# Recurrent gate products: four 64 by 64 tiles of the array in place of one block-diagonal 128 by 128 matrix

**Trace summary.** How to read it: one execution, slowest core, us unless ns; L and a number is a source line. 1 busy time by engine, 2 the same in 40 slices (tenths; PEclk the granted TensorE clock), 3 DMA queues, 4 the chain that set the end, 5 groups by cost and what they waited for, 6 DMA issues and landing times.

```text
span 1714.2 us, 20811 instructions
## 1 busy us (share of the span) xinstructions
PE 1636.8 (95%) x7914; PEld 1159.7 (68%) x7914; DVE 1398.9 (82%) x1324; ACT 1103.3 (64%) x855; POOL 172.6 (10%) x125
## 2 busy tenths in 40 slices
PE   4999989999999589999999999999999999999996
PEld 1788988888887456666666666666666666666664
DVE  3589999874344679899889898998898989989987
ACT  5255565535123467777777777777778777777775
POOL 2001101000000000120210101201101101012010
PEclk9999999999999789999999999999999999999998
DMA  9832211223243699999999999999999999999994
GB/s 379 330 111 78 67 38 50 74 75 89 85 131 129 270 342 373 388 371 378 384 371 381 383 374 391 365 383 387 368 382 378 380 390 368 377 389 371 376 384 151
DMA packets 142614, 492.59 MB, mean 287 GB/s; under 512 B 11306, under 2 KB 23754, under 8 KB 139505
## 3 DMA queue, kind: packets, MB, share of 16 engines
q1 hardware_dynamic: 137280, 475.75, 73.8%
q0 software_dynamic: 3824, 11.09, 2.9%
q10 hardware_dynamic: 1472, 5.25, 0.8%
HBM read 478.91 MB, written 13.16 MB: 287 GB/s over the span
## 4 chain that ended last, share of the span: by engine, by line
PE 80%; DMA 1%; DVE 1%; ACT 1%; another core or an unknown queue 0%; issue 0%; POOLq 0%; POOL 0%; DVEq 0%; ACTq 0%
PE ps L2004 61%; PE ps L1817 13%; PE ps L1878 2%; PE ps L1930 1%; PE ps L1983 1%; DMA xn_dram<-ring 1%; PE ps L1916 1%; PE ps L1977 0%; DMA ya<-xn_dram,idx_t 0%; DVE ring L1636 0%; PE ps L1751 0%; PE ps L1830 0%; DMA ring<-in_w_out 0%; DVE ring L1182 0%
## 5 line engine op out<-in xcount | busy, mean ns | idle before, releaser
L1556 DVE TENSOR_TENSOR ring_lo<-ring,w_hi 128x2048 fp32r<-128x2048 f32 x384 | 872.1, 2288 | 109.8 <-ACT w_hi L990 109.8
L990 ACT ACTIVATE w_hi<-ring 128x2048 fp32r<-128x2048 f32 x384 | 735.0, 1919 | 258.8 <-PE ps L2004 258.6
L2004 PE MATMUL ps<-w_hi,xe_hi 128*80 128x512 f32 x1024 | 402.9, 393 | 2.1 <-DVE xe_lo L1619 2.1
L2004 PE MATMUL ps<-ring_lo,xe_hi 128*80 128x512 f32 x1024 | 402.2, 393 | 0.0
L2004 PE MATMUL ps<-w_hi,xe_lo 128*80 128x512 f32 x1024 | 400.5, 391 | 0.0
L2004 PEld LDWEIGHTS ps<-w_hi,xe_hi 128*80 128x80 f32 x1024 | 151.6, 148 | 86.2 <-issue 2.7
L2004 PEld LDWEIGHTS ps<-w_hi,xe_lo 128*80 128x80 f32 x1024 | 151.6, 148 | 84.3 <-issue 0.4
L2004 PEld LDWEIGHTS ps<-ring_lo,xe_hi 128*80 128x80 f32 x1024 | 151.7, 148 | 81.1 <-issue 0.4
L2004 PE MATMUL ps<-w_hi,h_hi 128*80 128x512 f32 x512 | 203.1, 397 | 0.0
L2004 PE MATMUL ps<-ring_lo,h_hi 128*80 128x512 f32 x512 | 201.1, 393 | 0.0
L2004 PE MATMUL ps<-w_hi,h_lo 128*80 128x512 f32 x512 | 201.1, 393 | 0.0
(11 more groups left out here) (285 smaller groups left out, 1950.5 us busy)
## 6 DMA issues: line engine op xcount, KB each, us to landing
ring<-in_w_e SPq DMA_DIRECT2D x192, 2048.0 KB, 9.1
ring<-in_w_mod SPq DMA_DIRECT2D x24, 1024.0 KB, 14.8
ring<-in_w_in SPq DMA_DIRECT2D x12, 1024.0 KB, 5.2
ring<-in_w_in SPq DMA_DIRECT2D x16, 512.0 KB, 3.7
xr<-in_x_sample SPq DMA_DIRECT2D x8, 512.0 KB, 5.4
ring<-in_w_rnn_out SPq DMA_DIRECT2D x8, 512.0 KB, 3.8
ring<-in_w_conv_out SPq DMA_DIRECT2D x8, 512.0 KB, 3.8
ring<-in_w_out SPq DMA_DIRECT2D x8, 512.0 KB, 4.3
```

The source lines that it names most:

```text
L990: eng.activation(w_hi[m % 2][:, 2 * half:2 * half + 2, :], chunk(m)[:, 2 * half:2 * half + 2, :], ACT.Copy).then_inc(unit_hi, 1)
L1556: eng.tensor_tensor(w_lo(m)[:, 2 * half:2 * half + 2, :], w, w_hi[m % 2][:, 2 * half:2 * half + 2, :].bitcast(F32), ALU.subtract)\
L2004: ins = eng.matmul(ps[0:CAP, bank + b, :], x[:, k0 + kk, :], w[:, kk, 512 * b:512 * b + 512], start=first and kk == 0 and n == 0, stop=las ...
```

**Starting point.**

| what | value |
|---|---|
| time, median of 3 runs | 1715.84 us (1715.75 to 1717.59) |
| profiled execution | span 1714.2 us |
| TensorE matmul (PE) busy | 1636.8 us, 95% |
| VectorE (DVE) busy | 1398.9 us, 82% |
| ScalarE (ACT) busy | 1103.3 us, 64% |
| gate products, line 1751 | 128 records, median 433 ns each, from 103.2 to 279.9 us |
| gate sigmoids, line 805 | 32, median 797 ns each, from 106.9 to 280.3 us |

**Computes.**

```python
def rglru_direction(xc, gate_w, gate_b, lam, h0, reverse):
    xh = xc.reshape(B, L, RNN_HEADS, RNN_BLOCK)            # 16 heads of 64
    gates = jnp.einsum('blhi,ghij->gblhj', xh, gate_w).reshape(2, B, L, R)
    gates = gates + gate_b[:, None, None, :]
    r = jax.nn.sigmoid(gates[0])
    i = jax.nn.sigmoid(gates[1])
    log_a = -RG_C * r * jax.nn.softplus(-lam)
    a = jnp.exp(log_a)
    bterm = jnp.sqrt(-jnp.expm1(2.0 * log_a)) * (i * xc)
    ...                                                     # associative scan over tokens
```

**Modification.** The four gate products of one tile and one direction (two gates, two heads) are now eight matmuls of 64 by 64 weights, each placed on one quarter of the array by `tile_position=(row, col)`: the recurrence gate's two heads on the diagonal quarters, the input gate's two heads on the other two. The input gate's halves therefore come out on the other 64 partitions, and its sigmoid becomes two sigmoids of 64 partitions that write each half to its own place. The pair of gates is announced together, so waits count in twos, and the first product of a turn now waits for both copies of `xr`. The loop of three turns on TensorE's instruction stream is unrolled by the host language.

```diff
-                    eng.wait_ge(gate_done, i * 8 + (n + 1))
+                    eng.wait_ge(gate_done, i * 8 + (n + 2 - n % 2))
                     if n % 4 == 0:
                         eng.wait_ge(sum_done, i * 2 + (n // 4 + 1))
-                    eng.activation(dst, ps[:, b:b + 2, 0:LX // 2], ACT.Sigmoid,
-                                   bias=cur[:, G_GB + 2 * d + g, t:t + 1]).then_inc(gate_sig, 1)
+                    if g:
+                        eng.activation(dst[64:128], ps[0:64, b:b + 2, 0:LX // 2], ACT.Sigmoid,
+                                       bias=cur[64:128, G_GB + 2 * d + g, t:t + 1])
+                        eng.activation(dst[0:64], ps[64:128, b:b + 2, 0:LX // 2], ACT.Sigmoid,
+                                       bias=cur[0:64, G_GB + 2 * d + g, t:t + 1]).then_inc(gate_sig, 1)
+                    else:
+                        eng.activation(dst, ps[:, b:b + 2, 0:LX // 2], ACT.Sigmoid,
+                                       bias=cur[:, G_GB + 2 * d + g, t:t + 1]).then_inc(gate_sig, 1)
...
                 eng.wait_ge(gw_loaded, i * 64 + 64)
-                for n in range(8):
-                    t, d, g = n // 4, n // 2 % 2, n % 2
-                    b = GATE_BANKS[n % 4]
-                    if g == 0 and d == 0:
+                for n in range(4):
+                    t, d = n // 2, n % 2
+                    if d == 0:
                         eng.wait_ge(xc_ready, i * 2 + (t + 1))
+                    if n == 0:
+                        eng.wait_ge(xr_copied, i * 2 + 2)
                     if n == 1:
-                        eng.wait_ge(xr_copied, i * 2 + 2)
-                    if n == 2 or n == 3:
-                        eng.wait_ge(xg_sig, i * 2 + (n - 1))
-                    if n >= 4:
-                        eng.wait_ge(gate_sig, i * 8 + (n - 3))
+                        eng.wait_ge(xg_sig, i * 2 + 2)
+                    if n >= 2:
+                        eng.wait_ge(gate_sig, i * 8 + (2 * n - 2))
                     for h in range(2):
-                        ins = eng.matmul(ps[:, b + h, 0:LX // 2], gw[:, t, 2 * d + g, :],
-                                         xc[:, t, LX // 2 * h:LX // 2 * (h + 1)], start=True, stop=True)
-                    ins.then_inc(gate_done, 1)
+                        for g, row, col in ((0, 0, 0), (0, 64, 64), (1, 0, 64), (1, 64, 0)):
+                            ins = eng.matmul(ps[col:col + 64, GATE_BANKS[2 * d + g] + h, 0:LX // 2],
+                                             gw[row:row + 64, t, 2 * d + g, row:row + 64],
+                                             xc[row:row + 64, t, LX // 2 * h:LX // 2 * (h + 1)], start=True, stop=True,
+                                             tile_position=(row, col))
+                    ins.then_inc(gate_done, 2)
...
-            with eng.Fori(0, 3) as i:
+            for i in range(3):
                 gate_products(i)
                 for n in range(6):
                     channel_products(i + 1, n, gates=i)
```

**After the run.** Slower: a run takes 0.54% more time than it did.

The changed kernel takes 1725.65 us (median of 4 runs, 1724.43 to 1726.83) against 1715.80 us before (1714.87 to 1717.59), the median of 4 runs too. The medians differ by 9.8 us, a ratio of 1.0057; the recorded estimate of the ratio is 1.0054, 95% interval 1.0042 to 1.0067. The profiled execution of the changed kernel is its fastest (1724.43 us). It spans 1722.6 us, 8.4 more than the 1714.2 of before, and the traces are compared on that difference.

A forecast was written before the change was run, and what follows sets the result against it. The prediction took VectorE's glu product to hide TensorE's savings in the looped turns and ScalarE's sigmoids to set the last turn: 1715.8 + 2.2 = 1718.0 us. It predicted 1717.8 us, range 1713.8 to 1721.5.

The forecast's parts named there:

- the quarter tiles run side by side, and halve the time of the products: Four gate turns: each 4.62 us run of products falls to about 2.3, since tiles sharing the array run side by side.
- Two of its side estimates: TensorE saves about 9 us over the first three turns; quarter tiles one after another give about 1735 us.
- the extra sigmoids decide the last turn: Last turn: twelve sigmoids at 0.72 us from 274.7 end at 283.3 us instead of 281.14, delaying the output projections 2.2 us.
- the looped turns add between -1 and +1 us: Three looped turns: TensorE's gain only lengthens its 6.7 us wait for VectorE's glu product; net -1 to +1 us.
- a possible gain: Looped turns: if TensorE really sets them, 2 us of each turn's saving stays, 1712 us; faster by over 0.2% 0.15.
- the unrolling: TensorE's loop of three turns: unrolling changes only what TensorE fetches, and was given no time.
- The slow side that the prediction named: Gate turns: quarter tiles one after another, each run 9.2 us, kernel about 1735 us; slower by over 0.2% 0.23.

**Why the prediction was wrong.**

The prediction was 1717.8 us, with a range to 1721.5 and 0.62 for a difference within 0.2%. The kernel took 1725.65 us, 9.8 more than before. Three steps failed: the saving and loss of the first turn were called hidden, the clock was left out, and the row of sigmoids was priced too low.

**The main cause of the outcome** is the input gate's sigmoid cut into two. With it put back as one sigmoid of 128 partitions, in an otherwise unchanged version of the new kernel (which leaves two heads of that gate swapped), the time was 1714.0 us, 2.1 below the kernel before on the same chip. With the sigmoid cut in two in the kernel before, and nothing else changed, it was 1721.3 us, 5.2 above. The four extra sigmoids of a turn act in two ways: the row of sigmoids, which everything behind it waits for, gets longer; and TensorE, whose work was just made shorter, idles behind it, and its granted clock falls from 1.00 (2.4 GHz) to 0.50 (1.2 GHz).

**That the quarter tiles run side by side, and halve the time of the products,** was right. The prediction had 2.3 us for the products of a channel tile; they took 2.40 us, where before they took 4.60 to 4.62 us. Two of its side estimates do not follow from its rows: 2 x 2.3 us over three turns are 13.8 us and not 9, and tiles one after another would add 8 x 4.6 = 37 us of TensorE time, of which its 1735 us counts about half. The forecast time does not rest on them.

**That the extra sigmoids decide the last turn** was right in mechanism and too small. The prediction reckoned 12 sigmoids at 0.72 us from when ScalarE is free, 8.6 us and +2.2 us in all. The row took 9.82 us (277.40 to 287.22), 0.82 each, and the time from the last copy of `xr` to the first output projection grew by 3.35 us (9.77 to 13.12). The 0.72 came from a run of six whole sigmoids in 4.30 us, each of which starts about 0.1 us before its predecessor ends. Between the swapped halves that overlap is gone: from one start to the next are 0.80 to 0.83 us, and once 0.89, where the sigmoid waited for products at half clock. The prediction took the step between equal sigmoids for the step between unequal ones. This accounts for 1.2 us.

**That the looped turns add between -1 and +1 us** was the step that failed by its mechanism. It rested on TensorE waiting 6.7 us for VectorE there, so that TensorE's own time would not matter. Read by turn, the trace of before has none of that wait in turn 1, 2.0 us in turn 2 and 4.6 us in turn 3. For turn 2 the step holds: 55.76 us before and after, 55.79 with one sigmoid a gate. But turn 1 has no such slack, and there VectorE itself waited 2.0 us, which the prediction read and then spent on a possible gain. The products of the turn's second tile need banks that the sigmoids free, so the next projection started 10.42 us behind the copy instead of 8.65 (+1.8 us), and it began at half clock (about 1.7 us, by the version below that kept the clock up). Turn 1 took 55.01 us for 51.71, +3.3 us. In the version with one sigmoid that projection started 7.31 us behind the copy, and the turn took 50.24 us.

**The clock** was not in the prediction at all, and is the largest term it lacked: 2.45 us behind the last turn and the 1.7 us in turn 1. In the last turn TensorE idled 2.81, 1.04 and 2.54 us between its groups, the granted clock went to 0.50 at about 282 us and came back at about 292, and the first 240 matmul records of the output projections took 57.15 us for 54.70: +2.45 us. In turn 1 it went to 0.50 from about 112 to 118 us. When every product was issued twice, so that TensorE had work in that time, the clock stayed at 1.00 in turn 1, the turn fell from 55.01 to 53.33 us, and the whole kernel from 1725.65 to 1722.8 us (other session): useless work made it faster. In turn 2 the clock fell to 0.50 as well and cost nothing, since that turn had slack. The Trainium skill, "TensorE: Matmul & The Clock Gate", section "HAM oscillation — how this bites in real kernels", tells of the same pattern for waits on transfers, where a re-throttled TensorE starts each piece of work cold, that is at the low clock; here the waits are for ScalarE, and the traces agree with 0.50 behind the idle time.

**The sum** of the profiled executions is then +8.5 us up to the end of those 240 records, where the prediction had +2.2: 1.2 more in the last turn's row, 2.45 for the clock behind it, 2.1 in the three looped turns (+3.3, 0.0, -1.2) and 0.6 ahead of them, where nothing was changed. The -1.2 us is no work of the quarter tiles: with only the loop unrolled turn 3 took 58.93 us, against 60.25 before and 59.04 in the changed kernel.

**What was dismissed** rightly is the unrolling: alone it gave 1716.5 us against 1716.2. The slow side that the prediction named, quarter tiles that run one after another, did not come about; the slow side that did, TensorE made idle, was not named.

The Trainium skill warns of the first half of this in "TensorEngine Tiling (Array Packing)", section "PSUM Bottleneck": "Tiling speeds up TensorE but not PSUM evacuation". The traces agree, and go further: the tiling made the evacuation itself longer, 12 sigmoids in 9.82 us where there were 8, because it moved one gate's halves to the other partitions.

What stays open: before the change the clock was also at 0.50 between about 254 and 260 us, in turn 3, and in the changed kernel less so, which with the turn's -1.21 us is part of the balance. The profiled executions of the versions with an unrolled loop took 58.93 to 59.04 us in that turn, and the two with the loop 59.63 and 60.25; what decides the depth of that fall was not isolated, and unrolling alone made no difference in the time that can be measured.

**What to carry to other kernels.**

Count what empties PSUM before packing matmuls into the array: a layout that puts results on other partitions may cost an instruction each, and a sigmoid over 64 partitions took as long here (0.79 us) as one over 128 (0.80). Where TensorE is made faster behind or ahead of a slower engine, ask how long it will stand idle, and reckon with half clock in what follows. Here that was 5 us of projections at half clock, 2.45 us lost, behind idle times of 2.81, 1.04 and 2.54 us; it cost nothing where the turn had slack. Before calling a saving or a cost hidden, do it turn by turn; the one turn without slack sets what remains.

**What the runs showed of the hardware beyond that.**

Sigmoids of the same form on all 128 partitions started 0.70 us apart while each took 0.80 us ((4.30 - 0.80) / 5 for the run of six). With the sigmoid cut in two in the kernel before, each half in its own place, 128 partitions to the lower 64 took 0.70 us from start to start (276.82 to 277.52), the lower to the upper 64 took 0.79, and the upper 64 to 128 took 0.82. With the changed kernel's halves, which read one side and write the other, the steps are 0.80 to 0.83 us, apart from the one that waited for products. So the overlap of 0.1 us seems to be lost when an instruction begins at another partition than the one before it; that reading fits all these steps and was not isolated further. The Trainium skill, "ScalarE: Activation LUTs", section "What ACT_TABLE_LOAD costs", gives an overlap of about 93 ns for back-to-back ACTIVATEs; the traces agree for sigmoids that begin at the same partitions (0.10 us) and show no overlap for the others.
